# A third unit of seven block products in the first gate block

## The diff under test

`PATTERNS` has a row for each block of eight units, three value blocks and then four gate blocks; C is a whole unit and S one by seven products. In the fourth row, the first gate block, the third, fifth and seventh units are S instead of the fourth and sixth:

```diff
-PATTERNS = ('CCSCSCSC', 'CCSCSCSC', 'CCSCSCSC', 'CCCSCSCC', 'CCSCSCSC', 'CCSCSCSC', 'CCSCSCSC')
+PATTERNS = ('CCSCSCSC', 'CCSCSCSC', 'CCSCSCSC', 'CCSCSCSC', 'CCSCSCSC', 'CCSCSCSC', 'CCSCSCSC')
```

## What the kernel has to compute

```python
def hybrid_layer(x, w_in, b_gate, w_pool, pool_scale, w_proj_attn, w_proj_pool, w_out, ln_gamma, ln_beta):
    h = jnp.einsum('bsd,de->bse', x, w_in)
    q, k, v, z_attn, u_pool, z_pool, g_pre = jnp.split(h, idx, axis=-1)
    ...
    y_attn = o.astype(x.dtype) * jax.nn.silu(z_attn)
    y_pool = causal_pool_mixer(u_pool, w_pool, pool_scale) * jax.nn.silu(z_pool)
    gates = jax.nn.sigmoid((g_pre + b_gate).astype(jnp.float32)).astype(x.dtype)
    g_attn, g_pool = jnp.split(gates, 2, axis=-1)
    merged = g_attn * jnp.einsum('bsc,cd->bsd', y_attn, w_proj_attn) \
        + g_pool * jnp.einsum('bsc,cd->bsd', y_pool, w_proj_pool)
    out = jnp.einsum('bsd,de->bse', merged, w_out)
    return layer_norm(DEEPNORM_ALPHA * x + out, ln_gamma, ln_beta)
```

## The kernel as it stood

| what | before |
|---|---|
| time, median of 3 runs | 927.46 us (927.38 to 927.48) |
| the profiled execution's own time | 926.75 us |
| its span, first to last instruction | 924.9 us |
| PE (TensorE matmul) busy | 917.9 us, 99% |
| DVE (VectorE) busy | 720.8 us, 78% |
| ACT (ScalarE) busy | 441.6 us, 48% |
| PE's share of the chain that ended last | 98% |
| granted TensorE clock, mean | 0.999 |

### Its profile

The page is one execution under the profiler, slowest core; times in us unless marked ns, Lnnn a source line. Parts: engine busy times, 40 slices in busy tenths (PEclk is TensorE's granted clock), DMA queues, the critical chain, the costliest instruction groups (busy, mean ns, idle before and its releaser), DMA issues.

```text
span 924.9 us, 11792 instructions
## 1 busy us (share of the span) xinstructions
PE 917.9 (99%) x4778; PEld 784.2 (85%) x4778; DVE 720.8 (78%) x1053; ACT 441.6 (48%) x571; POOL 0.2 (0%) x4
## 2 busy tenths in 40 slices
PE   9999999999999999999999999999999999999997
PEld 7888888888888888888888889888888888888887
DVE  6998776778876776779877778998867898766866
ACT  6555534445644435346444445545534555433340
POOL 0000000000000000000000000000000000000000
PEclk9999999999999999999999999999999999999999
DMA  9756554546454554537554554465754646668432
GB/s 375 246 182 227 181 184 143 189 165 232 162 193 158 177 195 164 182 137 247 169 190 169 182 182 161 163 249 193 281 185 140 227 175 228 227 224 323 182 137 92
DMA packets 26858, 180.79 MB, mean 195 GB/s; under 512 B 3247, under 2 KB 3503, under 8 KB 6191
## 3 DMA queue, kind: packets, MB, share of 16 engines
q1 hardware_dynamic: 25776, 173.71, 52.3%
q10 hardware_dynamic: 1028, 6.33, 1.7%
HBM read 177.93 MB, written 2.10 MB: 195 GB/s over the span
## 4 chain that ended last, share of the span: by engine, by line
PE 98%; DVE 1%; DMA 0%; ACT 0%; DVEq 0%; issue 0%
PE proj_ps L526 27%; PE proj_ps L532 14%; PE attn_ps L518 9%; PE attn_ps L520 9%; PE attn_ps L519 9%; PE proj_ps L520 4%; PE proj_ps L519 4%; PE proj_ps L518 4%; PE mixed_ps L520 2%; PE mixed_ps L518 2%; PE mixed_ps L519 2%; PE value_ps L520 2%; PE value_ps L518 2%; PE value_ps L519 2%; PE mixed_ps L642 1%; PE proj_ps L567 1%
## 5 line engine op out<-in xcount | busy, mean ns | idle before, releaser
L1252 DVE TENSOR_TENSOR w_lo<-w_raw,w_hi 128x1024 fp32r<-128x1024 f32 (+1 forms) x354 | 405.4, 1189 | 60.5 <-ACT w_hi L911 60.0
L911 ACT ACTIVATE w_hi<-w_raw 128x1024 fp32r<-128x1024 f32 (+1 forms) x354 | 347.9, 1029 | 214.3 <-PE attn_ps L520 72.9
L526 PE MATMUL proj_ps<-xt,w_hi 128*128 128x512 f32 x1088 | 342.2, 396 | 0.0
L532 PEld LDWEIGHTS proj_ps<-xt,w_lo 128*128 128x128 f32 x1088 | 204.4, 188 | 48.2
L532 PE MATMUL proj_ps<-xt,w_lo 128*128 128x256 f32 x1088 | 213.9, 278 | 0.0
L526 PEld LDWEIGHTS proj_ps<-xt,w_hi 128*128 128x128 f32 x1088 | 165.9, 189 | 0.5
L918 ACT ACTIVATE corr<-proj_ps 128x256 f32<-128x256 f32 x70 | 26.8, 383 | 197.8 <-PE proj_ps L532 194.8
L518 PE MATMUL attn_ps<-w_hi,xt 128*128 128x512 f32 x235 | 91.4, 389 | 0.0
L519 PE MATMUL attn_ps<-w_lo,xt 128*128 128x512 f32 x235 | 91.4, 389 | 0.0
L520 PE MATMUL attn_ps<-w_hi,xt 128*128 128x512 f32 x235 | 91.4, 389 | 0.0
L1116 DVE TENSOR_TENSOR qk_f<-proj_ps,corr 128x256 f32<-128x256 f32 x46 | 19.5, 423 | 68.4 <-ACT corr L918 68.3
(11 more groups left out here) (287 smaller groups left out, 1226.0 us busy)
## 6 DMA issues: line engine op xcount, KB each, us to landing
w_raw<-in_weights SPq DMA_DIRECT2D x158, 1024.0 KB, 4.8
first_raw<-in_first SPq DMA_DIRECT2D x8, 640.0 KB, 7.8
bias_rows<-in_gate_bias ACTq DMA_DIRECT2D x4, 512.0 KB, 3.9
res<-in_x_rows ACTq DMA_DIRECT2D x1, 2048.0 KB
out_rows<-res SPq DMA_DIRECT2D x8, 256.0 KB, 2.1
gamma<-in_gamma_row ACTq DMA_DIRECT2D x1, 1024.0 KB
beta<-in_beta_row ACTq DMA_DIRECT2D x1, 1024.0 KB
mask<-in_mask SPq DMA_DIRECT2D x1, 512.0 KB, 18.0
```

What stands on the lines that cost most here:

```text
L526: mm(bank, w_hi[:, slot, k * P:(k + 1) * P], tile.rearrange("p a s -> p (a s)"), start=first, stop=False)
L532: done = mm(bank[:, SEQ:2 * SEQ], w_lo[:, slot, k * P:(k + 1) * P], tile[:, 0, :], start=False, stop=last)
L911: activation(w_hi[:, i % RING, cols], w_raw[:, n % RING, cols], ACT.Copy).then_inc(hi_split, 1)
L1252: tt(w_lo[:, i % RING, cols], w_raw[:, n % RING, cols], w_hi[:, i % RING, cols].bitcast(F32), ALU.subtract).then_inc(lo_split, 1)
```

## Forecast, written ahead of the run

TensorE was taken to bound the kernel where the change acts: 927.46 us plus a 3.72 us wait less 0.68 us for three matmuls, 3.04 us more, gives 930.5 us, range 929.2 to 932.4.

## Measured

The kernel needs nearly the same time, 0.41% more.

| | before | after |
|---|---|---|
| time, median of 6 runs each | 927.42 us (926.78 to 927.51) | 930.79 us (930.23 to 931.60) |
| ratio, 95% interval | | 1.0041 (1.0030 to 1.0052), 3.4 us slower |
| the profiled execution's own time | 926.75 us | 930.40 us |
| its span | 924.9 us | 928.6 us |
| PE matmul instructions | 4778 | 4775 |

What follows compares the result with a forecast made beforehand.

Steps and rivals of the forecast that it cites:

- the stand: At the third unit, TensorE waits from 582.10 us until VectorE's four multiplications end at about 585.82: 3.72 us.
- What is saved: Three matmuls fewer on TensorE, on the path that sets the end: 0.68 us less.
- just in time: VectorE's extra splits and sums later in the block run while TensorE works; if behind, some tenths to 2 us more.
- Nothing gives it back: TensorE is the limit after the block too, so the net 3.04 us more stays to the end.
- a dip of the granted clock after the stand: After TensorE's wait at the third unit, a lower granted clock would add time; no size given.
- The rival: Third unit finds the banks empty by 582.1 us; only three matmuls count: 926.8 us; chance 0.08 for within 0.2%.

## Review

### Why the prediction was right

The forecast was 930.5 us, slower; measured were 930.79 us against 927.42. The main cause is one wait: the first unit of seven products may start only when VectorE has emptied the PSUM banks that the pool map filled, and as the third unit it comes to that wait 3.44 us too early. With the banks emptied before TensorE gets there, and the three units of seven kept, the kernel took 926.30 us where the kernel before took 926.94 on the same chip: the loss is gone. That the forecast came within 0.3 us is partly luck: the stand was 0.28 us shorter than forecast, and 0.6 us more than the stand explains came from elsewhere, most likely from the clock (below).

- **What is saved.** The prediction took three matmuls at 0.227 us, 0.68 us. With the wait removed the median fell by 0.64 us; the interval of the ratio to before, 0.9982 to 1.0001, just reaches no change, but in the trace TensorE got through the block 0.7 us sooner, without a gap.
- **The stand.** The prediction summed VectorE's tasks in their new order: a raw split of three quarters, four sums, the low part of ya (the attention branch's rows), the split of the sums, then the multiplications, 13.0 us in all, and got a stand of 3.72 us. The same tasks took 12.80 us after the change, from 573.62 to 586.42, and the stand was 3.44. Some 0.2 us of the difference is in the tasks; the rest is that the raw split started 0.14 us earlier relative to TensorE, less 0.06 until TensorE went on. Before, that split started at 572.82 us, 0.04 after ScalarE had rounded the 1024 columns of its first half; now 512 columns were enough.
- **VectorE's order, not its load.** It was said that later splits would be just in time. They were: TensorE's list of waits has no other new entry, and VectorE's 4 us of extra busy time cost nothing in the kernel with the banks emptied first, where VectorE was busy for 46.55 of 47 us around this block. With only two units of seven, as before, but at the third and fifth places, the kernel took 932.01 us against 926.94, a stand of 3.43 us and slower matmuls after it, so it is the place that costs. With the low part of ya moved behind the multiplications, the stand was 2.06 us and the time 928.57.
- **Nothing gives it back.** The next gate block began 2.79 us later, counted from the second unit. That is 3.44 less 0.68, within 0.03.
- **What was left unsized.** The prediction named a dip of the granted clock after the stand without a number. It happens, in some executions: in the kernel with only the third and the fifth unit by seven products the clock fell to 0.50, the 1.2 GHz level, and the third unit took 6.5 us instead of 4.93: eight matmuls started 0.43 instead of 0.23 us apart, 1.6 us more. This is the likeliest reason that the median lies 3.4 and not 2.8 us above before and that the runs spread from 930.23 to 931.60. For the change itself it is argued, not shown: the profiled execution, of 930.40 us, had no dip, and the other five have no trace. Their mean granted clocks fit (0.999 in the two fastest of the six runs, 0.997 or 0.998 in the rest), but the interval of the loss, 2.8 to 4.8 us, does not quite exclude the stand alone. The Trainium skill, page "TensorE: Matmul & The Clock Gate", Part 1, says that an idle array falls back to 1.2 GHz and that cold matmuls of 512 columns then start 426.7 ns apart; the traces agree on the pace, with 0.43 us, but show the fall only after matmuls had run again for 1.0 and 1.5 us.

The rival, that the multiplications would not hold TensorE and that 926.8 us would come out (0.66 less than before), was wrong for this order, and right once the order was changed: with the banks emptied first the kernel took 0.64 us less than before.

### What to carry to other kernels

When a cheaper form of a step is moved earlier, look at what its first use waits for, and find the end of that producer in the trace in the producer's own new order: here a row of tasks ahead of four multiplications decided, not the busy share of VectorE. The price of a stand on a saturated TensorE was its length here, and 1.6 us more where the clock fell after it. If the wait can be met by reordering work that nobody needs soon, the cheaper form can keep its gain, as it did here.

### What the runs showed of the hardware

The granted clock fell to 0.50 after a stand of 2.06 us in one execution and after one of 3.43 us in another, and stayed at 1.00 after a stand of 3.44 us in a third, although TensorE had waited for nothing since the start of the kernel in all three. In the two traces with a dip it did not fall in the stand itself: full pace followed for 1.5 us (after the stand of 2.06) and 1.0 us (after that of 3.43), and then eight matmuls at half pace. What decides whether an execution dips was not settled. The first matmuls of the kernel vary too: the same first pair took 0.73 us in one execution and 1.22 in another, and after the next pairs the two traces lay 0.86 us apart, more than the gain that was sought. The profile shows a granted clock of 1.00 there in both, so what slows these matmuls stays open.

VectorE's subtraction of float32 tiles in SBUF took the same in every kernel: 0.68 to 0.69 us for 512 columns and 2.28 to 2.29 for 2048. The Trainium skill, page "VectorE: DVE Perf Modes", section on the TRN2 errata, gives 691 and 2291 ns for a float32 addition of the same two sizes; the traces agree within 0.01 us.
